# Recurrence of a two-layer trunk: lane inverses in two parts, state decay on ScalarE, outputs copied by direction, strict products ahead of the last doubling, 10 transfers a pair

### What is the reference?

```python
def rwkv7_scan(r, decay, k, v, kk, a, s0, reverse):
    def step(S, inp):
        r_t, w_t, k_t, v_t, kk_t, a_t = inp
        sa = jnp.einsum('bhvk,bhk->bhv', S, -kk_t)
        S = (S * w_t[:, :, None, :] + sa[..., None] * (kk_t * a_t)[:, :, None, :]
             + v_t[..., None] * k_t[:, :, None, :])
        return S, jnp.einsum('bhvk,bhk->bhv', S, r_t)
...
def rwkv_bidir(prep, inits):
    r, v, kk, _, dirs = prep
    o_sum, k_sum, finals = 0.0, 0.0, []
    for d, ((decay, kd, a), s0) in enumerate(zip(dirs, inits)):
        o, S = rwkv7_scan(r, decay, kd, v, kk, a, s0, reverse=(d == 1))
        o_sum = o_sum + o
```

### What was edited?

The transfers of a pair become 10 `dma_start` calls where there were 18: the two directions of a strict part go out in one, and the tiles of the inverse and of its transpose are laid out so that a group's 16 squares come back in one transfer. Both loads of the lanes now bring all 128 lanes, in plain and in scratch space, and two copies of 32 partitions turn the backward ones. The lanes' first steps (pairs, level 4) are called ahead of `double(gi, 4)` of an odd group; level 8 and the way out stay behind `take_solution`. A group's inverses are stored and taken back before the second group's are stored. The state's decay is done by ScalarE (`state_out`), and `take_outputs` treats each direction as its products end. `strict(gi + 3)` and its copy come ahead of the last doubling's products and copies.

```diff
@@ -589,10 +594,8 @@
 
                 if gi >= 2:
                     sp.wait_ge(S("sa_mm"), 2 * (gi - 1))
-                dst = tus[gi % 2].rearrange("p d a h t -> p (d a) (h t)")
-                for i in range(4):
-                    src = square_rows(inverse_kept, 8 * i + 4 * (gi % 2), 4)
-                    sp.dma_start(dst[:, i].rearrange("p (h t) -> p h t", t=P), src).then_inc(S(f"tu_in{gi % 2}"), 16)
+                dst = tu_homes[gi % 2].rearrange("p (q t) -> p q t", t=P)
+                sp.dma_start(dst, square_rows(inverse_kept, 16 * (gi % 2), 16)).then_inc(S(f"tu_in{gi % 2}"), 16)
 
             def inverse_blocks():
 
@@ -606,26 +609,23 @@
                 for j in range(4):
                     for gi in (2 * j, 2 * j + 1):
                         sp.wait_ge(S("a_done"), 2 * gi + 2)
-                        for d in range(2):
-                            sp.dma_start(square_rows(strict_kept, 8 * d + 4 * (gi % 2), 4), strict_of(gi)[:, d])\
+                        sp.dma_start(square_rows(strict_kept, 8 * (gi % 2), 8),
+                                     strict_home(gi).rearrange("p (q t) -> p q t", t=P)).then_inc(S("lane_moves"), 16)
+                    sp.wait_ge(S("lane_moves"), 128 * j + 32)
+                    for dst in (lane_n, lane_p[:, 0:256]):
+                        sp.dma_start(dst.rearrange("l (r c) -> l r c", c=LANE), square_blocks(strict_kept, 0, 16))\
+                            .then_inc(S("lane_moves"), 16)
+                    sp.wait_ge(S("lanes"), j + 1)
+                    for hf in range(2):
+                        if j:
+                            sp.wait_ge(S(f"tu_in{hf}"), 16 * j)
+                        for k, src in enumerate((lane_v, lane_p[:, 0:256])):
+                            sp.dma_start(square_blocks(inverse_kept, 16 * hf + 8 * k, 8),
+                                         src[64 * hf:64 * hf + 64].rearrange("l (r c) -> l r c", c=LANE))\
                                 .then_inc(S("lane_moves"), 16)
-                    sp.wait_ge(S("lane_moves"), 160 * j + 64)
-                    for d, dst in enumerate((lane_n, lane_p[:, 0:256])):
-                        sp.dma_start(dst[64 * d:64 * d + 64].rearrange("l (r c) -> l r c", c=LANE),
-                                     square_blocks(strict_kept, 8 * d)).then_inc(S("lane_moves"), 16)
-                    sp.wait_ge(S("lanes"), j + 1)
-                    if j:
-                        sp.wait_ge(S("tu_in0"), 64 * j)
-                        sp.wait_ge(S("tu_in1"), 64 * j)
-                    for d in range(2):
-                        for turned, src in enumerate((lane_v, lane_p[:, 0:256])):
-                            sp.dma_start(square_blocks(inverse_kept, 16 * d + 8 * ((1 - d) ^ turned)),
-                                         src[64 * d:64 * d + 64].rearrange("l (r c) -> l r c", c=LANE))\
-                                .then_inc(S("lane_moves"), 16)
-                    sp.wait_ge(S("lane_moves"), 160 * (j + 1))
-                    take_back(2 * j)
-                    if j < 3:
-                        take_back(2 * j + 1)
+                        sp.wait_ge(S("lane_moves"), 128 * j + 96 + 32 * hf)
+                        if 2 * j + hf < 7:
+                            take_back(2 * j + hf)
 
             EVEN = [(512 * c, min(512, ZT * P - 512 * c)) for c in range(7)]
             ODD = [(512, 512), (2048, 128), (0, 512), (1024, 512), (1536, 512), (2080, 512), (2592, 512)]
@@ -955,6 +955,14 @@
                         act.wait_ge(S("bk_turned"), 4 * j + 2 * (1 - d) + q + 1)
                         act.activation(bkt[:, d, q], bank[4 * d + q], ACT.Copy).then_inc(S("bkt"), 1)
 
+                def state_out(gi):
+                    for d in range(2):
+                        act.wait_ge(S("o_add"), taken(gi) + 2 * d + 1)
+                        for c in (2 * (gi % 2), 2 * (gi % 2) + 1):
+                            ins = act.activation(state[:, d, c], state[:, d, c], ACT.Copy,
+                                                 scale=carry[:, d, c, gi // 2:gi // 2 + 1])
+                    ins.then_inc(S("state_new"), 1)
+
                 keys_out(0, 1)
                 keys_out(0, 0)
                 for gi in range(8):
@@ -974,6 +982,8 @@
                     if hf == 0 and gi:
                         keys_out(j, 1)
                         keys_out(j, 0)
+                    if 0 < gi < 7:
+                        state_out(gi - 1)
                     if gi == 7:
                         for c in range(CT):
                             act.wait_ge(S("lora_psum"), 16 + c + 1)
...
                 def widen(gi, lv):
                     tu = tus[gi % 2]
                     if lv == LANE_LEVELS and gi % 2 and gi < 7:
                         pe.wait_ge(S("a_done"), 2 * (gi + 3))
+                    if lv == LANE_LEVELS and gi:
+                        pe.wait_ge(S("tu"), 4 * PE_LEVELS * gi)
                     for d in range(2):
...
@@ -1600,12 +1612,14 @@
                     if gi:
                         rest(gi, 0)
                     widen_z(gi, 6)
+                    if hf == 0 and j < 3:
+                        strict(gi + 2)
                     if gi and hf == 0:
                         turn_keys(j, 1)
-                    if hf == 0 and j < 3:
-                        strict(gi + 2)
                     if gi:
                         rest(gi, 1)
+                    if hf == 0 and j < 3:
+                        strict(gi + 3)
                     if gi and hf == 0:
                         pe.wait_ge(S("zs"), 2 * PE_LEVELS * (gi + 1))
                         turn_keys(j, 0)
@@ -1613,8 +1627,6 @@
                     if gi == 7:
                         gates(0)
                     widen(gi, 6)
-                    if hf == 0 and j < 3:
-                        strict(gi + 3)
                     if gi:
                         rest(gi, 2)
                     if gi == 7:
...
@@ -2166,17 +2178,12 @@
                 def take_outputs(gi):
 
                     j, hf = gi // 2, gi % 2
-                    ve.wait_ge(S("os_mm"), 2 * gi + 2)
-                    if j < 3:
-                        st = state[:, :, 2 * hf:2 * hf + 2]
-                        ve.tensor_tensor(st, st, psum[:, 6:8, 2 * P:3 * P].rearrange("p d (c v) -> p d c v", c=2), ALU.add)\
-                            .then_inc(S("ve_steps"), v.step())
-                        ve.wait_ge(S("ve_steps"), v.n)
-                        for d in range(2):
-                            ed = carry[:, d, 2 * hf:2 * hf + 2, j].unsqueeze(2).to_broadcast([P, 2, 64])
-                            ins = ve.tensor_tensor(st[:, d], st[:, d], ed, ALU.mult)
-                        ins.then_inc(S("state_new"), 1)
                     for d in range(2):
+                        ve.wait_ge(S("os_mm"), 2 * gi + d + 1)
+                        if j < 3:
+                            st = state[:, d, 2 * hf:2 * hf + 2]
+                            ve.tensor_tensor(st, st, bank[6 + d][:, 2 * P:3 * P].rearrange("p (c v) -> p c v", c=2), ALU.add)\
+                                .then_inc(S("o_add"), 1)
                         dst = three(oacc)[:, 2 * hf:2 * hf + 2, chunk_of(d, j) * P:(chunk_of(d, j) + 1) * P]
                         src = bank[6 + d][:, 0:2 * P].rearrange("p (c t) -> p c t", c=2)
                         if j % 2 == 0:
@@ -2184,7 +2191,9 @@
                         else:
                             ve.tensor_tensor(dst, dst, src, ALU.add).then_inc(S("o_add"), 1)
 
-                def lane_inverses(j):
+                turned = lambda ap: ap.rearrange("p (r c) -> p c r", c=LANE)
+
+                def lane_level(m):
 
                     def sums(out_, m):
                         q = LANE // (2 * m)
@@ -2200,6 +2209,13 @@
                             ve.tensor_tensor(lane_p[:, q * n:(q + 1) * n].rearrange("p (i j k) -> p i j k", i=m, j=m),
                                              lane_block(left[0], m, at + left[1], at + left[2], "r-c"),
                                              lane_block(right[0], m, at + right[1], at + right[2], "-cr"), ALU.mult)                                .then_inc(S("ve_steps"), v.step())
+
+                    products(m, (lane_n, 0, m), (lane_v, m, m))
+                    sums(lane_block(lane_n, m, 0, 0, "qrc"), m)
+                    products(m, (lane_v, 0, 0), (lane_n, 0, 0))
+                    sums(lane_block(lane_v, m, 0, m, "qrc"), m)
+
+                def lane_pairs(j):
 
                     def pairs():
 
@@ -2215,33 +2231,37 @@
                         ve.tensor_copy(b_(lane_v, 1, 2, "qc"), b_(lane_n, 1, 2, "qc")).then_inc(S("ve_steps"), v.step())
                         ve.wait_ge(S("ve_steps"), v.n)
 
-                    ve.wait_ge(S("lane_moves"), 160 * j + 96)
-                    turned = lambda ap: ap.rearrange("p (r c) -> p c r", c=LANE)
```

(60 more changed lines are left out.)

### Where does the old version spend its time?

One profiled execution on the slowest core, in us unless ns is written; L12 is line 12 of the kernel. 1 busy time (PEld: TensorE's weight loads), 2 busy tenths in 40 slices (PEclk: granted clock), 3 DMA queues, 4 the chain that ended last, 5 costly groups with the idle time before them and its releaser, 6 DMA issues.

```text
span 2294.8 us, 30570 instructions
## 1 busy us (share of the span) xinstructions
PE 2136.1 (93%) x12951; PEld 1712.7 (75%) x12951; DVE 862.9 (38%) x1280; ACT 745.6 (32%) x1066; POOL 920.9 (40%) x421
## 2 busy tenths in 40 slices
PE   5999999989995789898999999899999989988997
PEld 2677877868834677766778877677888868988996
DVE  3323123252277343446331222642223165447123
ACT  2422212263342111135322221432222266456343
POOL 0434443444323111014444434343444435437884
PEclk9999999999997676789999999999999999999998
DMA  9554346222201312231553354355323213314551
GB/s 326 176 184 159 107 156 220 92 92 87 88 10 26 74 48 63 84 111 65 192 184 138 101 184 147 101 182 195 110 74 110 84 41 129 111 59 130 186 180 72
DMA packets 231175, 279.79 MB, mean 122 GB/s; under 512 B 29845, under 2 KB 200867, under 8 KB 230724
## 3 DMA queue, kind: packets, MB, share of 16 engines
q1 hardware_dynamic: 228250, 272.84, 35.9%
q10 hardware_dynamic: 2794, 5.04, 0.6%
HBM read 267.38 MB, written 10.49 MB: 121 GB/s over the span
## 4 chain that ended last, share of the span: by engine, by line
PE 82%; DVE 8%; ACT 3%; DMA 3%; issue 2%; SPq 1%; ACTq 0%; POOL 0%; DVEq 0%; POOLq 0%
PE psum L1111 82%; DVE rs L1935 1%; DMA arena<-inverse_kept 1%; DMA arena<-in_ada_w 1%; DMA inverse_kept<-h 1%; DVE h L1914 1%; DMA arena<-in_x 1%; ACT arena L773 1%; DVE h L2200 1%; ACTq L685 0%; SPq L622 0%; DVE h L2192 0%; DVE arena L2136 0%; ACT L836 0%; PE psum L1483 0%
## 5 line engine op out<-in xcount | busy, mean ns | idle before, releaser
L2403 POOL TENSOR_TENSOR w_lo<-arena,w_hi 128x1024 fp32r<-128x1024 f32 x332 | 814.9, 2460 | 1035.8 <-ACT w_hi L744 1033.7
L1111 PE MATMUL psum<-u_hi,w_hi 128*128 128x512 f32 (+1 forms) x1888 | 699.6, 371 | 39.1 <-issue 15.0
L1111 PE MATMUL psum<-u_hi,w_lo 128*128 128x512 f32 (+1 forms) x1888 | 689.4, 365 | 0.0
L1111 PE MATMUL psum<-u_lo,w_hi 128*128 128x512 f32 (+1 forms) x1888 | 674.7, 363 | 0.0
L744 ACT ACTIVATE w_hi<-arena 128x1024 fp32r<-128x1024 f32 x332 | 349.1, 1058 | 735.3 <-PE psum L1111 723.7
L1111 PEld LDWEIGHTS psum<-u_hi,w_hi 128*128 128x128 f32 x1888 | 362.6, 192 | 132.3 <-issue 28.6
L1111 PEld LDWEIGHTS psum<-u_hi,w_lo 128*128 128x128 f32 x1888 | 362.9, 192 | 54.5
L1111 PEld LDWEIGHTS psum<-u_lo,w_hi 128*128 128x128 f32 x1888 | 358.5, 190 | 53.2 <-issue 0.5
L1111 PE MATMUL psum<-arena 64*64 64x64 f32 (+12 forms) x3140 | 312.3, 311 | 60.4 <-DMA arena<-inverse_kept 25.6
L1111 PEld LDWEIGHTS psum<-arena 64*64 64x64 f32 (+5 forms) x3140 | 227.2, 182 | 137.3 <-issue 55.4
L1884 DVE TENSOR_TENSOR tmp<-psum,tmp 128x512 f32<-128x512 f32 (+1 forms) x88 | 55.0, 625 | 582.9 <-ACT tmp L798 582.9
(11 more groups left out here) (265 smaller groups left out, 1495.2 us busy)
## 6 DMA issues: line engine op xcount, KB each, us to landing
arena<-in_ada_w SPq DMA_DIRECT2D x48, 1536.0 KB, 6.8
arena<-in_ffn_wg SPq DMA_DIRECT2D x44, 1024.0 KB, 5.3
arena<-in_ffn_wu SPq DMA_DIRECT2D x44, 1024.0 KB, 7.9
arena<-in_ffn_wd SPq DMA_DIRECT2D x20, 2048.0 KB, 8.4
arena<-in_ev_w_in SPq DMA_DIRECT2D x6, 2048.0 KB, 7.7
arena<-in_od_w_in SPq DMA_DIRECT2D x6, 2048.0 KB, 7.9
arena<-inverse_kept SPq DMA_DIRECT2D x32, 256.0 KB, 3.9
arena<-in_ffn_wd SPq DMA_DIRECT2D x4, 1024.0 KB, 5.2
```

Of the source, the lines that this page charges most:

```text
L1111: return pe.matmul(dst, w, x, start=first_, stop=last, skip_group_check=True)
L2403: pool.tensor_tensor(piece_shape(split_lo(pc), src), src, piece_shape(split_hi(pc).bitcast(F32), src), ALU.subtract).then_inc(S("lo_done"), 1)
```

### How fast was the old version?

| what | value |
|---|---|
| median of three runs | 2291.94 us |
| time of the profiled execution | 2296.65 us |
| span of the profiled execution | 2294.8 us |
| TensorE matmul busy | 2136.1 us (93%) |
| VectorE busy | 862.9 us (38%) |
| ScalarE busy | 745.6 us (32%) |
| GpSimd busy | 920.9 us (40%) |
| mean granted clock of TensorE | 0.947 |

### What was predicted before the run?

The prediction took TensorE's chain of small products to set the time where the change acts. It summed 6 + 2 + 8 - 3 = 13 us gained, so 2279 us, within 2267 to 2291.

### Faster or slower?

The changed kernel takes 2259.86 us (median of four runs, 2251.99 to 2266.20), against 2295.21 us for the kernel before on the same chip. The medians lie 35 us apart. The prediction was 2279 us within 2267 to 2291, so the direction was right and the size was under half of what came. The profiled execution took 2261.72 us, with a span of 2259.9 us.

What follows compares the result with a forecast made beforehand.

Steps and rivals of the forecast that it cites:

- the time in which TensorE stops: TensorE's stops in the recurrence, taken as the most to win back: 25.6 us for the inverses' return, 10.3 us for output banks.
- The return of the inverses: TensorE's wait for the inverses to come back: 2 us gained in the first pair, 6 of 8.7 us in the others.
- the chain: Fourth pair's lanes up to TensorE's start: about 4.4 us shorter, 3.1 from lanes' work done earlier, about 1.3 from stores.
- one transfer for four: The inverses' return in one transfer, moving as many bytes as four did: counted as no gain.
- The output banks: TensorE's wait for VectorE's copies that free the output banks: 8 of 10.3 us gained.
- The cost of the lanes' pairs and level 4: Lane work ahead of odd groups' first doubling copies, needing the doubled loads: 1 us charged in three groups, 3 us.
- the way in which it could lose: Late doubled loads hold the doubling in three groups: 18 us against 16 gained, 2294 us; no chance of its own given.

### Why was the prediction wrong in its size?

Main cause: TensorE's granted clock in the recurrence rose from 0.74 to 0.84, and the same 3128 matmul records held it for 201.7 us where they had held it for 227.5. That is 25.8 of the 33.0 us by which the stretch shrank; idle time gave 7.2. By these clocks TensorE was granted the lower of its two levels for about 135 us of the stretch before, and for about 72 us after. What raised the clock is shown only in part. Some of the pauses that the change took away had the clock fall to the lower level behind them. And with 160 unread products put in ahead of TensorE's waits in the kernel before, and nothing removed, the clock of the stretch rose to 0.90 and the kernel ran at 0.9954 (0.9936 to 0.9971) of its time. That run filled pauses and also gave TensorE denser work, so it doesn't tell the two apart.

The forecast took the time in which TensorE stops as the most that the change can take back: 25.6 us of waits for the inverses to return and 10.3 us for the output banks. This is the step that failed. It gave every product the same length after as before, and so had no term for the clock, which made 25.8 us. The profile ahead of the change had the warning: the granted clock stood at 6 to 8 tenths in the six slices with the small products, and at 9 in nearly all others. A 2.5 us wait for the banks, from 826.6 us, was followed by a slice of 5 us at 0.50. The Trainium skill, page "TensorE: Matmul & The Clock Gate", section "HAM oscillation — how this bites in real kernels", tells of this kind of loss, where a wait lets the array fall back so that the next tile's products start at half rate; the trace agrees, with 0.50 behind the pause.

Term by term:

- The return of the inverses: 2 us forecast in the first pair and 6 in the later ones; measured 2.0 (16.9 to 14.9) and 5.3 (8.7 to 3.4). The numbers are right, the reason for the second is not shown. The forecast gave it mainly to the divided lanes, which do shorten the chain (3.2 us from the divided lanes, 3.1 forecast). But with the lanes whole and all else changed there was no wait for the return behind the first pair at all, and with only the order of the strict products changed, for which the forecast had no term, it fell to 1.1 us. So that number came out in part by luck. That one transfer for four gives nothing by itself was right: the return takes 6.3 us, about 6.0 before.
- The output banks: 8 of 10.3 us forecast; all 10.3 us went from the stretch. Right in kind, a little low. With either the outputs' part or the lanes' division taken out of the change, 8.3 us of these waits were left, so it takes both.
- The cost of the lanes' pairs and level 4, put ahead of the first doubling: 3 us forecast, 7.8 measured (TensorE waits 8.1 us for the first doubling's copies, 0.3 before). VectorE waits 20.8 us in three groups for the lanes' loads. The term was too small by more than half. The forecast had also named the way in which it could lose: the doubled loads land so late that the doubling is held in three groups, at 18 us. They did land late and hold it, but in two groups, for 4.4 and 3.2 us.
- These three give 9.8 us for the 13 forecast, and TensorE's idle time shrank by 7.2 us. Had the products kept their speed, the forecast would have been too high. The clock, which had no term at all, made the rest.

Which parts carry it is less simple than the forecast's sum, because they do not add. Outputs by direction with the decay on ScalarE, alone, took 2272.92 us (ratio 0.9924). The transfers alone (0.9987) and the order of the strict products alone (0.9990) gave nothing clear, and together little, 0.9979 (0.9961 to 0.9996). But the full change without the outputs' part was still at 0.9883, and without the divided lanes at 0.9851; neither stands clear of the full change's 0.9855 by the intervals. So each of these two parts can stand in for the other, and without both little of the gain is left. One reason that fits, though no run shows it by itself: when the return comes earlier, TensorE reaches the banks earlier, and the wait there grows (10.3 to 13.4 us with the transfers alone), so the shortened return pays only once VectorE frees the banks sooner, by either of the two parts.

What stays open is what sets how long the clock stays down. The sum of the pauses does not: with the outputs' part undone TensorE idled 30.5 us, about as long as before the change (31.9), and ran at 0.88. The length of a single pause does not either. With the outputs' part undone, a pause of 2.47 us cost less than 4 us at the lower level, in the two slices below:

```profile
876.78 2.14 PE L1111 MATMUL psum<-arena 64*128 64x128 f32 x32 [2.47 <-DVE arena L2187]
```

```profile
875.00:880.00 5.00, 3.22 (x42) 0.86 0.01 3
880.00:885.00 5.00, 5.00 (x48) 0.80 0.31 100
```

With the lanes whole, 30 us at 0.50 went with a pause of 2.76 us, though TensorE was busy for 29.5 of them:

```profile
897.99 2.08 PE L1121 MATMUL psum<-arena 64*128 64x128 f32 x16 [2.76 <-DVE arena L2190]
```

```profile
897.50:927.50 30.00, 29.51 (x274) 0.50 0.33 78
```

And the kernel before ran at 0.59, 0.50 and 0.54 in the three slices of 5 us from 910 us, all of them fully busy, with only 0.7 us of idle time in the slice ahead. So the pauses are not the whole trigger. Where they lie among the products, and which products those are, may matter; no run varied that alone. Each of these clocks is also read from one execution of its kernel.

### What carries over to other kernels?

Where TensorE's granted clock is below full speed and it pauses a few microseconds between small products, price a pause at its own length and also at the slow stretch that may follow it (here from under 4 to about 30 us at half clock), and read the clock in short slices around it. Parts of a change that shorten two waits in one loop should be tried together: each alone may only lengthen the other wait. Before moving work ahead of a step, look at when its inputs land, not only at whether the engine is idle there.

### What did the runs show of the hardware?

A pause of 2.5 us on TensorE, from 826.6 us in the kernel before, was followed by a slice of 5 us wholly at the lower level of the clock; behind pauses of nearly the same length the clock was down for less than 4 us in one kernel and for about 30 us in another. And the clock differs from run to run of one program: the kernel before took 2281.55 us in a run whose mean granted clock was 0.953 and 2303.86 us in one at 0.944, so a profile of one run can stand 10 us off the median.

The same two multiplications of the state on VectorE took 2.11 us at 891.43 us, while GpSimd was working, and 0.49 us at 959.62 us, in a stretch (939.4 to 1009.5 us) in which GpSimd did nothing. Of the six times that they run, the two beside GpSimd's work took 2.10 and 2.11 us (826.23 and 891.43 us) and the other four 0.49 us each. The first of these ran ahead of the copies that ended TensorE's 2.5 us wait for the output banks. Two of the six, from the chain of the kernel before:

```profile
891.43 2.11 DVE arena L2177 x2
...
959.62 0.49 DVE arena L2177 x2
```

So beside GpSimd's work the decay took four times its shorter length; that GpSimd is the reason was not tried. On ScalarE the decay's four operations took 1.05 us at 848.00 us in the changed kernel, at a time when GpSimd did nothing.
